# Three projection tiles per chunk in the first loop of a two-block transformer kernel, with a pair's softmax steps at three places in the order

### Which function is being tuned?

```python
mod = cond @ w_ada[l] + b_ada[l]                    # cond = silu(c); six rows of 1024
sh1, sc1, g1, sh2, sc2, g2 = jnp.split(mod, 6, axis=-1)
h = _rms(x, ln1_g) * (1 + sc1) + sh1
u = h @ w_in[l]                                     # 1024 x (3*512 + 8 + 3*512)
fq, fk, fv, fg, dq, dk, dv = jnp.split(u, splits, axis=-1)
# fox: 8 heads of 64, q and k normalised per head
cum = jnp.cumsum(log_sigmoid(fg + b_f), axis=-1)
s = fq @ fk.T * scale + cum[:, None] - cum[None, :]  # cum[:, None] is constant in a row
fox_out = softmax(where(mask, s, -inf)) @ fv
# diff: 4 heads, two score maps each
p = softmax(q1 @ k1.T + alibi) - lam * softmax(q2 @ k2.T + alibi)
diff_out = _rms(p @ dv, diff_norm_g) * (1 - lam_init)
x = x + g1 * (concat(fox_out, diff_out) @ w_out)
h2 = _rms(x, ln2_g) * (1 + sc2) + sh2
x = x + g2 * ((silu(h2 @ w_gate) * (h2 @ w_up)) @ w_down)
```

### What does the change do?

- The loop over the chunks of h takes all three fox tiles per chunk: slabs are 128 x 1536 instead of 128 x 1024, the operand is prepared one chunk ahead instead of two, and a slab's split stands ahead of the operand's two parts. The three tiles hold six PSUM banks, so the small products of a chunk share one bank.
- The step "scores" is cut in three: maxima ("scores"), exponentials ("exp", behind the transposes of the pair before) and normalisation ("probs", at the start of the pair's own turn). BETWEEN has fewer filler pieces per pair. The first diff tile is made before the attention loop, with the first pair's heads and scores within it.
- cum[:, None], constant in a row, is no longer added to the fox scores (softmax doesn't change by it); its transposes and additions are gone.
- The diff normalisation is done in two halves, the first inside the attention loop. The second norm of the first block is applied by a matmul with a diagonal matrix of the row factors in place of scaled copies and transposes, half of it ahead of the second row tile's factors. The modulation's transposes are split and one is earlier.
- Two small loads move from SyncE's queue to ScalarE's, some w_ada products move in the order, and one stretch splits slabs one step less ahead.

```diff
-BETWEEN = {"fox": (2, 1, 1, 2, 2), 1: (2, 1, 1, 2, 1), 2: (2, 1, 1, 1, 1), 3: (2, 0, 1, 1, 1),
-           "diff": (2, 0, 1, 0, 1), 7: (1, 0, 1, 0, 1),
+BETWEEN = {"fox": (2, 0, 1, 1, 1), 3: (1, 0, 1, 1, 1), "diff": (1, 0, 1, 0, 1), 7: (1, 0, 0, 0, 1),
            "moba": (2, 0, 1, 0, 1), 8: (2, 0, 1, 0, 0), 15: (2, 1, 1, 0, 1)}
...
+            out += [("probs", u)]
             if u != us[-1]:
                 out += [("scores", u + 1)]
             if moba and u != us[0]:
                 out += [("back", u - 1)]
-            out += fill(c[0]) + [("probsT", (u, 0))] + ([("probsT", (u, 1))] if moba else []) + fill(c[1])
+            out += fill(c[0]) + [("probsT", (u, 0))] + ([("probsT", (u, 1))] if moba else [])
+            if u != us[-1]:
+                out += [("exp", u + 1)]
+            out += fill(c[1])
...
+            if u == FOX_P + 2:
+                out += [("diffnorm", 0)]
+            if u == FOX_P + 3:
+                out += [("diffnorm", 1)] + turns("diff", 0, (0,))
...
-    fox = [tile("fox", n, KC, "h") for n in range(2)]
+    fox = [tile("fox", n, KC, "h") for n in range(3)]
...
-        slabs.append(dict(weight="w_in", row=j * P, chunks=1, col=0, cols=2 * W))
-        pair = [("piece", dict(T=fox[n], k=j, slab=j, off=n * W, first=n == 0, last=n == 1)) for n in range(2)]
-        if j < KC - 2:
-            order += [pair[0], *rows(j + 2), pair[1], ("xT", j + 2), *column(j + 2), *early]
-            order += {KC - 4: [("setup", 0)], KC - 3: early + [("relbias", 0)]}.get(j, [])
-        elif j == KC - 2:
-            order += [pair[0], *early, ("vectors", 0)]
-            second = pair[1]
-        else:
-            order += [pair[0], ("evac", fox[0]), second, pair[1], ("evac", fox[1])]
-    order += early + [("fgate", 0), ("unit", 0), ("logf", 0), ("unit", 1)]
-    now = whole("fox", 2, "w_in", 2 * W, "h")
-    order += insert(now, (4, early), (5, [("cum", 0)]), (6, [("heads", 0)]))
+        slabs.append(dict(weight="w_in", row=j * P, chunks=1, col=0, cols=3 * W))
+        step = [("piece", dict(T=fox[n], k=j, slab=j, off=n * W, first=n == 0, last=n == 2)) for n in range(3)]
+        if j < KC - 1:
+            order += rows(j + 1) + step[:1] + [("xT", j + 1), ("col", j + 1), *early, ("part0", j + 1)]
+            order += step[1:]
+            order += {KC - 3: [("setup", 0)], KC - 2: [("relbias", 0)]}.get(j, [])
+        else:
+            order += step[:1] + [("evac", fox[0])] + early + step[1:2] + [("evac", fox[1]), ("vectors", 0)]
+            order += step[2:] + [("evac", fox[2])]
+    order += early + [("lam", 0), ("fgate", 0), ("unit", 0), ("logf", 0), ("unit", 1)]
     tail = []
     for n in range(3):
         tail += whole("diff", n, "w_in", 3 * W + FOX + n * W, "h")
-    tail = insert(tail, (11, [("unit", 2)]), (20, [("unit", 3)]), (23, ada[8:10]))
+    tail = insert(tail, (4, early), (6, [("heads", 0)]), (9, early + [("scores", 0), ("heads", 1), ("exp", 0)]),
+                  (11, [("unit", 2)]), (20, [("unit", 3)]), *[(20 + j, [ada[8 + j]]) for j in range(6)])
...
-    order += [("diffnorm", 0)] + ada[20:21] + turns("diff", 0, (0, 1)) + ada[21:22]
-    order += slab(wo[0], "w_out", 0, 4) + [("evac", wo[0])]
+    order += ada[20:22] + turns("diff", 0, (1,)) + insert(slab(wo[0], "w_out", 0, 4), (2, [("mod", 1)])) + [("evac", wo[0])]
...
-    order += [("mod", 2), ("norm", 1)]
-    order += turns("norm", 1, (0, 1)) + parts("norm", 1, (0, 1)) + turns("norm", 1, (2, 3)) + parts("norm", 1, (2, 3))
+    order += [("norm", 1), ("first", 0), ("mod", 2), ("first", 1)]
+    order += turns("norm", 1, (0, 1)) + parts("norm", 1, (0, 1)) + [("first", 2), ("first", 3)]
+    order += turns("norm", 1, (2, 3)) + [("split", None)] + parts("norm", 1, (2, 3))
...
-                            dve.tensor_scalar(mcum[:, a % 2, 0:P], mask[:, P:2 * P], cumq[:, 0, a:a + 1], None, ALU.add)
-                            dve.tensor_scalar(mcum[:, a % 2, P:3 * P], mask, cumq[:, 1, a:a + 1], None, ALU.add
-                                              ).then_inc(mcum_in, 1)
-                            dve.wait_ge(mcum_in, a + 1)
-                            bias = [mcum[:, a % 2, c0:c1] for c0, c1 in QB]
+                            bias = [mask[:, P:2 * P], mask]
...
+                    for t in range(TB):
+                        dve.wait_ge(rs1_made, t + 1)
+                        dve.tensor_scalar(diag[:, t, :], ident, nrs[:, 1, t:t + 1], None, ALU.mult).then_inc(diag_made, 1)
```

More of the change, by code:

```diff
@@ L180, in plan @@
     early = [("split", None)]
-    order += [("cond", 0), ("chunk", 0), ("sums0", 0), ("norm", 0), ("rows", 0), ("early", 0), *early, ("xT", 0), *column(0)]
-    order += [*rows(1), ("xT", 1), *early, *column(1)]
+    order += [("cond", 0), ("chunk", 0), ("sums0", 0), ("norm", 0), ("rows", 0), ("early", 0), ("xT", 0), ("col", 0), *early,
+              ("part0", 0)]
     for j in range(KC):
-        slabs.append(dict(weight="w_in", row=j * P, chunks=1, col=0, cols=2 * W))
-        pair = [("piece", dict(T=fox[n], k=j, slab=j, off=n * W, first=n == 0, last=n == 1)) for n in range(2)]
-        if j < KC - 2:
-            order += [pair[0], *rows(j + 2), pair[1], ("xT", j + 2), *column(j + 2), *early]
-            order += {KC - 4: [("setup", 0)], KC - 3: early + [("relbias", 0)]}.get(j, [])
-        elif j == KC - 2:
-            order += [pair[0], *early, ("vectors", 0)]
-            second = pair[1]
-        else:
-            order += [pair[0], ("evac", fox[0]), second, pair[1], ("evac", fox[1])]
-    order += early + [("fgate", 0), ("unit", 0), ("logf", 0), ("unit", 1)]
-    now = whole("fox", 2, "w_in", 2 * W, "h")
-    order += insert(now, (4, early), (5, [("cum", 0)]), (6, [("heads", 0)]))
+        slabs.append(dict(weight="w_in", row=j * P, chunks=1, col=0, cols=3 * W))
[4 more added lines that the diff above has]
+            order += {KC - 3: [("setup", 0)], KC - 2: [("relbias", 0)]}.get(j, [])
+        else:
+            order += step[:1] + [("evac", fox[0])] + early + step[1:2] + [("evac", fox[1]), ("vectors", 0)]
+            order += step[2:] + [("evac", fox[2])]
+    order += early + [("lam", 0), ("fgate", 0), ("unit", 0), ("logf", 0), ("unit", 1)]
     tail = []
@@ L199, in plan @@
         tail += whole("diff", n, "w_in", 3 * W + FOX + n * W, "h")
-    tail = insert(tail, (11, [("unit", 2)]), (20, [("unit", 3)]), (23, ada[8:10]))
+    tail = insert(tail, (4, early), (6, [("heads", 0)]), (9, early + [("scores", 0), ("heads", 1), ("exp", 0)]),
+                  (11, [("unit", 2)]), (20, [("unit", 3)]), *[(20 + j, [ada[8 + j]]) for j in range(6)])
     wo = [tile("w_out", n, KC, "mix") for n in range(2)]
     fill = slab(wo[0], "w_out", 0, 0) + slab(wo[1], "w_out", W, 0)
-    tail += insert(fill, *[(j, [ada[10 + j]] + ([("grow", 0)] if j == 5 else [])) for j in range(8)])
-    order += [("scores", 0), ("heads", 1), ("lam", 0)] + tail[:3]
-    tail = tail[3:]
+    tail += insert(fill, *[(2 * j, [ada[14 + j]] + ([("grow", 0)] if j == 2 else [])) for j in range(4)])
+    ahead = tail.index(("unit", 2))
+    order += tail[:ahead]
+    tail = tail[ahead:]
     order += attention(list(range(FOX_P + DIFF_P)), tail, ada[18:20])
-    order += [("diffnorm", 0)] + ada[20:21] + turns("diff", 0, (0, 1)) + ada[21:22]
-    order += slab(wo[0], "w_out", 0, 4) + [("evac", wo[0])]
+    order += ada[20:22] + turns("diff", 0, (1,)) + insert(slab(wo[0], "w_out", 0, 4), (2, [("mod", 1)])) + [("evac", wo[0])]
     order += insert(slab(wo[1], "w_out", W, 4), (1, [("sums", (1, 0))])) + [("evac", wo[1]), ("sums", (1, 1))] + ada[22:24]
-    order += [("mod", 2), ("norm", 1)]
-    order += turns("norm", 1, (0, 1)) + parts("norm", 1, (0, 1)) + turns("norm", 1, (2, 3)) + parts("norm", 1, (2, 3))
+    order += [("norm", 1), ("first", 0), ("mod", 2), ("first", 1)]
+    order += turns("norm", 1, (0, 1)) + parts("norm", 1, (0, 1)) + [("first", 2), ("first", 3)]
+    order += turns("norm", 1, (2, 3)) + [("split", None)] + parts("norm", 1, (2, 3))
     late = []
@@ L230, in plan @@
                 m = FOX_P + DIFF_P
-                now = insert(now, (0, [("heads", m)]), (3, [("scores", m), ("heads", m + 1)]))
+                now = insert(now, (0, [("heads", m)]), (3, [("scores", m), ("heads", m + 1), ("exp", m)]))
             order += now
@@ L267, in plan @@
         if it[0] == "piece" and it[1]["first"] and it[1]["slab"] >= KC + 2:
-            while split <= min(it[1]["slab"] + min(2, it[1]["slab"] + 1), len(slabs) - 1):
+            held = tiles[it[1]["T"]]["name"] == "w_out" and it[1]["k"] == 4 and tiles[it[1]["T"]]["n"] == 1
+            while split <= min(it[1]["slab"] + (1 if held else 2), len(slabs) - 1):
                 out.append(("split", split))
@@ L414, in build @@
         g2row = sb("g2row", [P, D], F32, g)
+        diag = sb("diag", [P, TB, P], F32, g)
         tmpb = affb[:, :, :].rearrange("p c s -> p (c s)").rearrange("p (t w) -> p t w", t=TB)
@@ L526, in build @@
         norm_rs = sem("norm_rs")
```

(161 more changed lines are left out.)

14 lines of the change are left out of this document (removed).

### Where does the old version spend its time?

How to read it: one execution, slowest core, us unless ns; L and a number is a source line. 1 busy time by engine, 2 the same in 40 slices (tenths; PEclk the granted TensorE clock), 3 DMA queues, 4 the chain that set the end, 5 groups by cost and what they waited for, 6 DMA issues and landing times.

```text
span 817.2 us, 10224 instructions
## 1 busy us (share of the span) xinstructions
PE 775.0 (95%) x3955; PEld 616.8 (75%) x3955; DVE 466.4 (57%) x607; ACT 390.6 (48%) x544; POOL 59.4 (7%) x70
## 2 busy tenths in 40 slices
PE   3988899988999999999999999999999999999995
PEld 2667675656888889888878887777888888888884
DVE  3466676747565556464595436555565656545364
ACT  3255666644344334353634356665455545335252
POOL 2004030010000000000280000000010000000001
PEclk9999999999999999999999999999999999999998
DMA  9998336895655347656749464333565645564601
GB/s 275 289 361 274 112 105 254 312 397 195 219 194 184 125 155 232 232 180 203 255 162 331 155 205 154 105 104 111 170 194 162 200 156 201 164 201 154 206 26 51
DMA packets 86785, 158.73 MB, mean 194 GB/s; under 512 B 5226, under 2 KB 23875, under 8 KB 84690
## 3 DMA queue, kind: packets, MB, share of 16 engines
q1 hardware_dynamic: 84562, 151.16, 55.7%
q0 software_dynamic: 2128, 6.90, 2.7%
q10 hardware_dynamic: 48, 0.01, 0.0%
HBM read 156.99 MB, written 1.08 MB: 193 GB/s over the span
## 4 chain that ended last, share of the span: by engine, by line
PE 82%; DVE 5%; issue 3%; SPq 3%; ACT 3%; DMA 2%; POOL 1%; DVEq 0%; POOLq 0%; ACTq 0%
PE PS L872 25%; PE PS L874 24%; PE PS L873 24%; PE PS L986 3%; DMA raw<-in_w_ada 2%; PE PS L1066 1%; ACT whi L1165 1%; PE PS L960 1%; DVE wlo L1377 1%; PE PS L1037 1%; SPq L802 1%; PE PS L1092 1%; PE PS L1021 1%; SPq L790 1%; POOL hrs L1780 1%
## 5 line engine op out<-in xcount | busy, mean ns | idle before, releaser
L1377 DVE TENSOR_TENSOR wlo<-raw,whi 128x2048 fp32r<-128x2048 f32 (+1 forms) x126 | 280.2, 2226 | 190.4 <-ACT whi L1165 162.4
L1165 ACT ACTIVATE whi<-raw 128x2048 fp32r<-128x2048 f32 (+1 forms) x126 | 227.1, 1804 | 156.2 <-PE PS L874 156.2
L872 PE MATMUL PS<-whi,hT 128*128 128x512 f32 (+1 forms) x704 | 280.6, 399 | 2.2 <-issue 1.9
L874 PE MATMUL PS<-whi,hT 128*128 128x512 f32 (+1 forms) x704 | 272.8, 388 | 0.0
L873 PE MATMUL PS<-wlo,hT 128*128 128x512 f32 (+1 forms) x704 | 272.7, 387 | 0.0
L872 PEld LDWEIGHTS PS<-whi,hT 128*128 128x128 f32 x704 | 133.5, 190 | 33.1 <-issue 8.4
L874 PEld LDWEIGHTS PS<-whi,hT 128*128 128x128 f32 x704 | 133.3, 189 | 27.5
L873 PEld LDWEIGHTS PS<-wlo,hT 128*128 128x128 f32 x704 | 133.7, 190 | 23.9
L872 PE MATMUL PS<-whi,hidT 128*128 128x512 f32 x216 | 84.5, 391 | 0.0
L874 PE MATMUL PS<-whi,hidT 128*128 128x512 f32 x216 | 84.1, 389 | 0.0
L873 PE MATMUL PS<-wlo,hidT 128*128 128x512 f32 x216 | 84.1, 389 | 0.0
(11 more groups left out here) (227 smaller groups left out, 643.7 us busy)
## 6 DMA issues: line engine op xcount, KB each, us to landing
raw<-in_w_in SPq DMA_DIRECT2D x36, 1024.0 KB, 5.1
raw<-in_w_ff SPq DMA_DIRECT2D x32, 1024.0 KB, 5.2
raw<-in_w_ada SPq DMA_DIRECT2D x16, 1024.0 KB, 6.9
raw<-in_w_gate SPq DMA_DIRECT2D x10, 1024.0 KB, 5.4
raw<-in_w_up SPq DMA_DIRECT2D x10, 1024.0 KB, 5.1
raw<-in_w_down SPq DMA_DIRECT2D x10, 1024.0 KB, 5.2
raw<-in_w_ada SPq DMA_DIRECT2D x16, 512.0 KB, 7.2
raw<-in_w_out SPq DMA_DIRECT2D x8, 1024.0 KB, 5.1
```

What stands on the lines that cost most here:

```text
L872: pe.matmul(o, ah, wh, start=(k == 0), stop=False)
L874: return pe.matmul(o, al, wh, start=False, stop=end)
L1165: act.activation(split_view(whi, i), slab_view(raw, slot, i), ACT.Copy).then_inc(hi_made, 1)
L1377: dve.tensor_tensor(split_view(wlo, i), slab_view(raw, slot, i), whole(split_view(whi, i)), ALU.subtract).then_inc(lo_made, 1)
```

### How fast was the old version?

| | us |
|---|---|
| median of 3 runs | 817.25 (817.03 to 818.22) |
| profiled execution, its own time | 818.92 |
| span of the profiled execution | 817.2 |
| TensorE (PE) busy | 775.0 (95%) |
| DVE busy | 466.4 (57%) |
| ScalarE (ACT) busy | 390.6 (48%) |
| GpSimd (POOL) busy | 59.4 (7%) |

### Did it help?

Change in run time: +2.1%.

The changed kernel takes 834.68 us (833.41 to 836.16) beside 817.74 us of the kernel before: a ratio of 1.0207, 95% interval 1.0184 to 1.0230. It is slower by about 17 us, and the whole loss lies between 70 and 212 us. The profiled execution took 835.55 us, with a span of 833.8.

A forecast was written before the change was run, and what follows sets the result against it. The prediction took the kernel to be bound by TensorE (775.0 of 817.2 us busy). Its terms, 8 (loop) + 3 (attention) - 3 (fewer fillers) + 3 (norms) = 11 us, gave 806 us, range 799 to 813.

The forecast's parts named there:

- The loop gives 8 us: Loop over chunks of h: the third tile's eight pieces (11 us) run between chunk arrivals; 8 us gained was counted.
- The forecast's eleven pieces: Loop, kernel before: pieces TensorE still has after the last chunk's row products, before the first scores; 1.4 us each.
- In attention, earlier normalisation and the dropped forget constant give back 3 us: Attention: transposes of probabilities wait 5.2 us for DVE; earlier normalisation and no row-constant addition give back 3 us.
- Fewer filler pieces cost 3 us: Attention: the third tile no longer fills, so fewer pieces stand between a pair's steps; 3 us of new waits charged.
- The norms give 3 us: Diff and second norm: waits of 1.9 and 2.1 us shrink by half or more, with short steps behind: 3 us.
- The contrary case: Attention and loop: fewer pieces expose 1.5 us per pair, eight pairs; transfers hold the loop: 820 us; slower had chance 0.06.

The follow-up runs named there:

- kernel with one place: The changed kernel with each pair's exponentials and normalisation put back directly behind its maxima, all else as changed: 814.24 us, ratio 0.9958 to the kernel before.

### Why was the prediction wrong?

The main cause: the change moved a pair's normalisation from directly behind its exponentials to the start of the pair's own turn. DVE takes its work in the order of the program, and there the normalisation stands behind the halves of weight slabs (2.29 us each, and the wait for ScalarE's half ahead of it) and, for the last pair, behind the new diff normalisation; TensorE then has nothing to transpose: its transposes of probabilities waited 14.6 us for DVE, where before they had waited 5.2. With normalisation and exponentials put back directly behind the maxima, and all else as changed, the kernel took 814.24 us instead of 834.68. With the normalisation alone moved ahead it took 820.86, and with the exponentials alone put back 831.07. The kernel before, with only maxima, exponentials and normalisation moved to the change's three places, took 832.84 us instead of 817.98.

In the kernel with only the exponentials put back, those of the last diff pair were ready at 167.4 us, and DVE, idle for the 5.58 us up to 172.07, did not take the normalisation until 174.88. The Trainium skill says in "DVE: scalar operands, raw-bit mode, write accounting and state across instructions", section 5, that DVE's queue is one in-order queue. The trace just told agrees.

The steps of the forecast:

- *The loop gives 8 us.* Right in the way it works, with some luck in the size. Three tiles per chunk brought TensorE through the same work, up to the end of the forget gate, at 69.0 us instead of 79.1: 10 us, with the last chunk's products at 54.90 us (54.5 had been estimated). But of these 10 us the loop itself gives about 5.8 as an estimate: the gate ends 5.1 us later than before (69.0 against 63.9), with eight more pieces of 1.37 us done. The other 4.3 are the kernel before waiting 2.6 us for the running sum that the dropped forget constant needed, with its transposes and a granted clock of 0.50 for 2.7 us behind that; in the changed kernel a wait of 3.1 us for the first pair's heads follows soon behind the gate. (The forecast's eleven pieces behind the last chunk's products are thirteen in the trace; its sum does not use the count.)
- *In attention, earlier normalisation and the dropped forget constant give back 3 us of the 5.2 us that the transposes waited.* This step failed, by sign and by size. I read "at the start of the pair's turn" as early, because it is the first step of the turn. Before, pair u+1 was normalised within turn u, directly behind its exponentials, so the start of turn u+1 is later, by all that DVE does in the rest of turn u. Putting exponentials and normalisation back gave 20.4 us, so the placement cost about that. The 5.2 us were misread too: they were not a wait for the normalisation. In the kernel before, the first pair's had ended at 85.1 us (the row at 84.53); its transposes came at 93.13 because they use a bank of the second pair's scores, whose maxima (to 92.98) stood behind a weight slab:

```profile
84.53 0.55 DVE L1614 TENSOR_SCALAR sc<-sc,rinv 128x128 f32<-128x128 f32 x2
...
88.41 2.29 DVE L1377 TENSOR_TENSOR wlo<-raw,whi 128x2048 fp32r<-128x2048 f32 x1 [1.70 <-ACT whi L1165]
...
92.55 0.42 DVE L1606 CUSTOM_DVE_ANT_0 sc<-PS,mcum 128x256 f32<-128x256 f32 x1
```
```profile
93.13 0.52 PE L1066 MATMUL PS<-con,sc 128*128 128x128 f32 x3 [2.72 <-DVE nmax L1606]
```

  The other two of these waits (to 110.36 and 125.98 us) ended with the next pair's maxima too. An earlier normalisation could not have shortened them. What the dropped constant is worth was not measured by itself.
- *Fewer filler pieces cost 3 us.* A cost of this kind may exist, but not as put. With the steps in one place, the stretch from the forget gate's end to the first piece (six matmuls of 128 x 512) of the block's second half takes 122.2 us (68.3 to 190.56), against 116.6 in the kernel before (79.1 to 195.67): 5.7 us longer, though the norms gave some back. The trace puts it at the start of attention rather than in every pair: TensorE waits 3.1 us for the first pair's normalised heads and 5.4 us for the second pair's (3.4 in the changed kernel), with only the first diff tile ahead of them. That is read from the waits, and no run isolates it.
- *The norms give 3 us.* About right, as far as waits tell (no run isolates it): waits of 1.9 and 2.1 us before the diff and the second norm's transposes became one of 1.1 us, and in the kernel with one place 0.5 and 1.1.
- *The contrary case: fewer pieces expose each pair's chain, and with loop transfers the time is 820 us.* It named the right stage and the wrong cause: the kernel before, with all its pieces, took 832.84 us by the places alone.

The loss is larger than TensorE's added idle time, because its clock fell after the waits. In the changed kernel the granted clock was 0.71 from 160 to 170 us and 0.68 from 180 to 190, each behind an idle stretch of 4.8 and 5.4 us, that is, part of the time at 1.2 and part at 2.4 GHz. The windows view, changed kernel and kernel with one place, from the end of the forget gate to the first piece of the second half (busy time and number of instructions of TensorE first, granted clock third from the end):

```profile
69.00:212.31 143.31, 114.81 (x669) 78.68 (x669) 77.34 (x193) 66.33 (x157) 16.30 (x20) 0.90 0.60 206
```
```profile
68.32:190.56 122.24, 105.45 (x669) 73.67 (x669) 78.16 (x193) 67.07 (x157) 16.37 (x20) 0.97 0.67 242
```

In the changed kernel TensorE is idle for 28.5 us (143.31 less 114.81), with one place for 16.8: 11.7 us of the 21.1 between the two. The other 9.4 are the same 669 matmuls taking longer, at a clock of 0.90 instead of 0.97: a value product of six matmuls (pair 5's) took 1.65 us there and 0.94 us with one place.

### What carries over to other kernels?

Where an engine works through one order, "first step of the next turn" is late: before pricing a moved step, list what stands ahead of it on that engine up to its new place, above all what can itself be waiting (here a slab's half waiting for another engine), and compare the moment its inputs are ready. A short step that feeds the bounding engine belongs directly behind what makes it ready, ahead of long prefetch work. And where a change bundles parts, price them one by one by where they act: here a lead of 10 us was hidden by a move that cost 20.

### What did the runs show that was not expected?

The exponentials put back alone gave 3.6 us, the normalisation moved ahead alone 13.8; both in one place gave 20.4. The 3 us beyond the sum are little more than the uncertainty of the second figure (about 2.5 us either way), so an interaction is not shown.

In the second block's attention the same three places cost next to nothing: from the first piece of the feed-forward part at the end of the first block on, the rest takes 621.5 us in the changed kernel, 621.7 in the same kernel with the steps in one place, and 621.5 in the kernel before. (With the three places alone in the kernel before it took 623.8; why is open.) In that attention a pair's transposes take the exponentials as they are, and the division by the row sums comes after the product with v, so no DVE step lies between exponentials and transposes. This is read from the kernel, and no run tests it as the reason.
